# A four-stage transformer trunk on eight cores: opening loads by halves of rows, angles on VectorE, and another order of weight splits in the first feed-forward

## What was changed

At the beginning, `load_ada01` brings rows 0 to 511 of scale and shift, and then rows 512 to 1023 of both, in place of all rows of one and then of the other. `h_sums` works on 128 x 512 (shift and scale side by side), 8 dependent instructions in place of 2 chains of 8 and two joins on 128 x 256. Bytes are the same. The small loads are issued by ScalarE, so the first `ada_w` load is the first one on SyncE. The angles are computed by VectorE ahead of the sums (one fused instruction per part in place of two). `warm_up` puts 4 and 6 filler products on TensorE ahead of and behind the first `h_fold`.

In the first feed-forward the split of the next block's weights moves ahead of the activations of the step, other slots are used, splits of tiles 11 and 12 (the second block's gate-and-up tiles) come before or around its first step, and the late modulation sums are taken two at a time ahead of `rest_ft`. In front of the second feed-forward the loads have another order (`LATE_LOADS`), one split moves earlier and 18 filler products are added. One pair of row loads moves from the middle of the first feed-forward to its end.

```diff
-ADA_FIRST = [0, 0] + [1] * 19 + [0]
+ADA_FIRST = [0, 0] + [0, 2] * 9 + [0, 1]
...
-    out += [(name, idx, TW, (0, RING + 2, 2)[m] if m < 3 else (m - 3) % 4) for m, (name, idx) in enumerate(order)]
-    out += [("w_qkv", (k,), TW, slot) for k, slot in ((4, RING + 3), (5, 2))]
+    out += [(name, idx, TW, (0, RING + 2)[m] if m < 2 else (1, 2, 0, 3)[(m - 2) % 4]) for m, (name, idx) in enumerate(order)]
+    out += [("w_qkv", (k,), TW, slot) for k, slot in ((4, RING + 3), (5, RING))]
...
+LATE_LOADS = [("w", 2), ("w", 3), ("w", 1), ("w", 0), ("wo1", 1), ("wo1", 2), ("w", 4), ("w", 5), ("wo1", 3)]
...
@@ SyncE
-            sp.dma_start(cond_in[:], A["cond"]).then_inc(c_in, 16)
-            for dst, name in ((pos_i, "pos"), (freq, "freq"), (consts_in, "consts")):
-                sp.dma_start(dst[:], A[name]).then_inc(pos_in, 16)
-
             def load_ada01(j):
-                for v in range(2):
-                    q = 2 * j + v
+                for part in range(2):
+                    q = 2 * j + part
                     if q >= 4:
                         sp.wait_ge(sums_ok, q - 3)
-                    sp.dma_start(ada0[q % 4][:], A["ada_w"][0, v, :, :, j * HB:(j + 1) * HB].rearrange("k p n -> p k n"))\
-                        .then_inc(ada0_in[q % 4], 16)
+                    rows = slice(KC // 2 * part, KC // 2 * (part + 1))
+                    for v in range(2):
+                        sp.dma_start(ada0[q % 4][:, :, v, :],
+                                     A["ada_w"][0, v, rows, :, j * HB:(j + 1) * HB].rearrange("k p n -> p k n"))\
+                            .then_inc(ada0_in[q % 4], 16)
...
@@ TensorE
+            warm_up(4)
             h_fold(0)
+            warm_up(6)
...
             keep_clock(16, 5)
             h_transposes(0, 2, 4, 2)
+            keep_clock(18, 6)
             feed_forward(1)
...
@@ ScalarE, feed_forward (VectorE likewise)
                     if layer == 0 and t == 0 and 0 < b < NF:
                         split(WT["w_dn", 0, b - 1])
+                        if b + 1 < NF:
+                            split(WT["w_gu", 0, b + 1, 0])
                     if u:
                         round_ft(u - 1)
...
                     n = GN[layer]["U", u]
+                    if layer == 0 and t and 0 < b < NF - 1:
+                        split(WT["w_gu", 0, b + 1, 1])
...
                     if layer == 0:
                         if u == 0:
                             round_ht(1, 0, 2)
-                        if b + 1 < NF:
-                            split(WT["w_gu", 0, b + 1, t])
-                        elif t == 0:
+                        if b == NF - 1 and t == 0:
...
             root(0, 0)
+            split(11)
             round_ht(0, 0, 6)
+            split(12)
...
@@ VectorE
+            dve.wait_ge(pos_in, 16 * 3)
+            angles()
             dve.wait_ge(cond_ok, 1)
             h_sums(0, 0)
             h_sums(0, 1)
...
@@ GpSimd
             pool.wait_ge(ht_mm[1], 2)
-            load_rows(2)
...
             pool.dma_start(b_rows[:], A["b_qkv"][0].partition_broadcast(P)).then_inc(bias_in, 16)
+            load_rows(2)
```

More of the change, by code:

```diff
@@ L100, in weight_tiles @@
             order += [("w_dn", (0, b - 1))]
-    out += [(name, idx, TW, (0, RING + 2, 2)[m] if m < 3 else (m - 3) % 4) for m, (name, idx) in enumerate(order)]
-    out += [("w_qkv", (k,), TW, slot) for k, slot in ((4, RING + 3), (5, 2))]
+    out += [(name, idx, TW, (0, RING + 2)[m] if m < 2 else (1, 2, 0, 3)[(m - 2) % 4]) for m, (name, idx) in enumerate(order)]
+    out += [("w_qkv", (k,), TW, slot) for k, slot in ((4, RING + 3), (5, RING))]
+    order = []
     for b in range(NF + 1):
         if b < NF:
-            out += [("w_gu", (1, b, 0), TW, 0), ("w_gu", (1, b, 1), TW, 1)]
+            order += [("w_gu", (1, b, 0)), ("w_gu", (1, b, 1))]
         if b:
-            out += [("w_dn", (1, b - 1), TW, 2 if b < NF else 0)]
-    return out
+            order += [("w_dn", (1, b - 1))]
+    return out + [(name, idx, TW, m % 3) for m, (name, idx) in enumerate(order)]
 W = weight_tiles()
@@ L121 @@
 EXTRA = 3
-WO1_AFTER = {}
 FFN1 = WT["w_gu", 1, 0, 0]
@@ L127 @@
 LAND += [[4, 3, *Q_PLACES, 5][n % (RING + EXTRA)] for n in range(len(W) - FFN1)]
-WO1_AFTER.update({FFN1 + 2: 1, FFN1 + 3: 2, FFN1 + 4: 3})
+LATE_LOADS = [("w", 2), ("w", 3), ("w", 1), ("w", 0), ("wo1", 1), ("wo1", 2), ("w", 4), ("w", 5), ("wo1", 3)]
 LANDED = [LAND[:n + 1].count(LAND[n]) for n in range(len(W))]
@@ L265, in build @@
         pt_lo = at("pt_lo", [P, NB, 2 * P], F32R, 188)
-        ada0 = [at(f"ada0_{k}", [P, KC, HB], F32, 24 + 8 * k) for k in range(4)]
-        acc01 = at("acc01", [P, 2, 2, 2, HB], F32, 56)
+        ada0 = [at(f"ada0_{k}", [P, KC // 2, 2, HB], F32, 24 + 8 * k) for k in range(4)]
+        acc01 = at("acc01", [P, 2, 2 * HB], F32, 56)
         wi_raw = at("wi_raw", [P, 2, 2, INW], F32, 72)
@@ L308, in build @@
         wo1 = [at(f"wo1_{m}", [P, TW], F32, kib) for m, kib in enumerate((72, 100, 80, 92))]
-        wq_last = at("wq_last", [P, TW], F32, 112)
+        wq_last = at("wq_last", [P, TW], F32, 32)
         bo_rows = at("bo_rows", [P, D], F32, 168)
@@ L395, in load_w @@
                 elif place == RING + 1:
-                    sp.wait_ge(gu_mm, 2 * NF)
+                    sp.wait_ge(skv_mm, 2)
                 elif place == RING + 2:
@@ L467, in load_wo1 @@
                 sp.dma_start(wo1[m][:].rearrange("p (x i n) -> p x i n", x=2, i=2), src).then_inc(wo1_in[m][0], 16)
-            for n in range(len(W)):
+            for n in list(range(FFN1)) + list(range(FFN1 + 6, len(W))):
                 for s in ADA_LOADS.get(n, ()):
@@ L483, in _ @@
                     load_wo1(0)
-                if n in WO1_AFTER:
-                    load_wo1(WO1_AFTER[n])
+                    for kind, m in LATE_LOADS:
+                        load_w(FFN1 + m) if kind == "w" else load_wo1(m)
             for i in range(2):
@@ L509, in keep_clock, with warm_up @@
                               skip_group_check=True)
+            def warm_up(count):
+                for _ in range(count):
+                    pe.matmul(ps[:, 3, 0:2 * P], ident32[:], trig[:, 0:2].rearrange("p r a f -> p (r a f)"), start=True, stop=True,
+                              skip_group_check=True)
             def h_fold(j):
@@ L517, in h_fold @@
                         col = FOLD0 + 4 * j + 2 * i + v
-                        mm = pe.matmul(ps[:, 7, col:col + 1], acc01[:, j % 2, v, 0, tok(i)], ones[:, 0:1],
+                        mm = pe.matmul(ps[:, 7, col:col + 1], acc01[:, j % 2, v * HB + i * P:v * HB + i * P + P], ones[:, 0:1],
                                        start=j + i + v == 0, stop=True, skip_group_check=True)
@@ L1039, in slot_done @@
                     return (wo_used, idx[0] + 1) if idx[0] < 3 else (y_mm[1], 2)
+                if name == "w_gu" and idx == (0, NF - 1, 1):
+                    return sq_mm, 4
+                if name == "w_dn" and idx == (0, NF - 2):
+                    return y2_mm, 2 * WKV
                 if name == "w_gu":
@@ L1045, in slot_done @@
                     layer, b = idx
-                    return ff_used, 2 * NF + b + 1 if layer else 2 * b + 2 + (b == NF - 2)
-                return y2_mm, 2 * WKV
+                    return ff_used, 2 * NF + b + 1 if layer else 2 * b + 2
             def split(n):
@@ L1090, in scale_h @@
                 ins.then_inc(hhi_ok, 1)
+            act.dma_start(cond_in[:], A["cond"]).then_inc(c_in, 16)
+            for dst, name in ((pos_i, "pos"), (freq, "freq"), (consts_in, "consts")):
+                act.dma_start(dst[:], A[name]).then_inc(pos_in, 16)
             act.wait_ge(c_in, 16)
@@ L1299, in feed_forward @@
                     n = GN[layer]["U", u]
+                    if layer == 0 and t and 0 < b < NF - 1:
+                        split(WT["w_gu", 0, b + 1, 1])
                     if layer and b == NF - 1:
                         split(WT["w_dn", 1, b])
-                    if layer and b + 1 < NF:
+                    if layer and 0 < b < NF - 1:
                         split(WT["w_gu", 1, b + 1, 0])
@@ L1371, in _ @@
             keys_transposed()
-            split(WT["w_gu", 1, 0, 0])
             window_exponentials(0)
@@ L1376, in _ @@
             query_transposed(1)
+            split(WT["w_gu", 1, 0, 0])
             window_out(0)
@@ L1391, in _ @@
             root(0, 2)
+            split(WT["w_gu", 1, 1, 0])
             round_ht(0, 2, 4)
@@ L1418, in rotate, with angles @@
                 return dve.tensor_tensor(out2, tmp[2], tmp[3], ALU.add)
[L1421 to L1425, removed]
-                    dve.wait_ge(fold0_mm, j - 1)
[L1427 to L1436, removed]
+            def angles():
+                own(dve.tensor_copy(pos_f[:], pos_i[:]))
+                for t in range(2):
+                    own.tick(dve.tensor_scalar(ang[:, t * H2W:(t + 1) * H2W], freq[:, H2:H2 + H2W], pos_f[:, t:t + 1], None,
```

(57 more changed lines are left out.)

## The program it belongs to

```python
cond = jax.nn.silu(c)
for i in range(DEPTH):                                   # 2 layers
    mod = (cond @ ada_w[i] + ada_b[i])[:, None, :]       # 1024 x 6144 weights per layer
    sh_m, sc_m, g_m, sh_f, sc_f, g_f = jnp.split(mod, 6, axis=-1)
    h = x * (1.0 + sc_m) + sh_m
    y = mla_mixer(...) if i % 2 == 0 else swa_mixer(...) # latent attention, then windowed attention
    x = layer_norm(DEEPNORM_ALPHA * x + g_m * y, ln_mix_g[i], ln_mix_b[i])
    h = x * (1.0 + sc_f) + sh_f
    y = (jax.nn.silu(h @ w_gate) * (h @ w_up)) @ w_down  # 1024 -> 2816 -> 1024
    x = layer_norm(DEEPNORM_ALPHA * x + g_f * y, ln_ffn_g[i], ln_ffn_b[i])
```

## Where the time went without the edit

| What | Value |
|---|---|
| median of 3 runs | 663.09 us (661.52 to 663.23) |
| the profiled execution | 666.9 us, span of its slowest core 665.1 us |
| TensorE busy | 596.9 us, 90% of the span |
| VectorE busy | 494.4 us, 74% |
| moved by DMA | 153.48 MB, mean 231 GB/s |
| chain of waits, by engine | TensorE 55%, VectorE 18%, DMA 13% |
| TensorE busy, 550 to 590 us (start of the second feed-forward) | 36.40 of 40 us |

### One profiled run, no edit

How to read it: one execution, slowest core, us unless ns; L and a number is a source line. 1 busy time by engine, 2 the same in 40 slices (tenths; PEclk the granted TensorE clock), 3 DMA queues, 4 the chain that set the end, 5 groups by cost and what they waited for, 6 DMA issues and landing times.

```text
span 665.1 us, 8078 instructions; the slowest of 8 cores (653.6 to 665.1 us)
## 1 busy us (share of the span) xinstructions
PE 596.9 (90%) x3031; PEld 484.7 (73%) x3031; DVE 494.4 (74%) x622; ACT 311.9 (47%) x429; POOL 187.9 (28%) x188
## 2 busy tenths in 40 slices
PE   0798998989999999797989979999999997999993
PEld 0676887879999788585768758778766655877872
DVE  3988586676766776568987668886976765999886
ACT  1734545645554552532433314342424545777771
POOL 8200163869798864101112121110000000000000
PEclk9999989999999999899999979999999998999998
DMA  7999733434433583679999998997876960899970
GB/s 191 275 296 299 234 127 102 127 130 154 159 127 99 187 292 121 207 237 294 329 320 323 303 301 264 318 318 274 262 249 179 250 241 26 287 329 342 342 281 32
DMA packets 42102, 153.48 MB, mean 231 GB/s; under 512 B 4256, under 2 KB 16576, under 8 KB 32080
## 3 DMA queue, kind: packets, MB, share of 16 engines
q1 hardware_dynamic: 33488, 123.25, 57.5%
q0 software_dynamic: 8576, 29.73, 14.5%
HBM read 152.44 MB, written 0.52 MB: 230 GB/s over the span
## 4 chain that ended last, share of the span: by engine, by line
PE 55%; DVE 18%; DMA 13%; ACT 5%; issue 5%; SPq 4%; DVEq 0%; ACTq 0%
PE ps L495 14%; PE ps L497 13%; PE ps L496 13%; DMA ada_raw<-in_ada_w 7%; DVE w_lo L1407 5%; ACT w_hi L1065 3%; DMA ada<-in_ada_w 2%; PE ps L991 2%; DMA w_raw<-in_w_dn 2%; SPq L421 2%; DMA x_c<-in_xt 2%; PE ps L685 2%; PE ps L756 1%; DVE acc L1725 1%; PE ps L975 1%
## 5 line engine op out<-in xcount | busy, mean ns | idle before, releaser
L1407 DVE TENSOR_TENSOR w_lo<-w_raw,w_hi 128x2048 fp32r<-128x2048 f32 (+1 forms) x77 | 182.2, 2372 | 35.7 <-ACT w_hi L1065 35.4
L1065 ACT ACTIVATE w_hi<-w_raw 128x2048 fp32r<-128x2048 f32 (+1 forms) x77 | 144.7, 1895 | 19.7 <-PE ps L497 13.7
L495 PE MATMUL ps<-w_hi,ht_hi 128*128 128x512 f32 x280 | 115.6, 413 | 10.0 <-DVE w_lo L1407 5.4
L497 PE MATMUL ps<-w_hi,ht_lo 128*128 128x512 f32 x280 | 110.9, 396 | 0.0
L496 PE MATMUL ps<-w_lo,ht_hi 128*128 128x512 f32 x280 | 110.5, 395 | 0.0
L1980 POOL TENSOR_TENSOR acc<-acc,ada_raw 128x1024 f32<-128x1024 f32 x32 | 79.8, 2494 | 10.8 <-DMA acc<-in_ada_b 8.5
L495 PEld LDWEIGHTS ps<-w_hi,ht_hi 128*128 128x128 f32 x280 | 53.4, 191 | 22.5 <-DVE w_lo L1407 6.5
L2000 POOL DMA_DIRECT2D ada_raw<-in_ada_w x48 | 25.9, 539 | 151.0 <-DVE acc L1725 92.1
L495 PE MATMUL ps<-w_hi,ft_hi 128*128 128x512 f32 x128 | 52.7, 412 | 12.9 <-DVE w_lo L1407 9.2
L497 PEld LDWEIGHTS ps<-w_hi,ht_lo 128*128 128x128 f32 x280 | 53.4, 191 | 12.1
L496 PEld LDWEIGHTS ps<-w_lo,ht_hi 128*128 128x128 f32 x280 | 53.5, 191 | 10.9 <-issue 0.7
(11 more groups left out here) (293 smaller groups left out, 1244.9 us busy)
## 6 DMA issues: line engine op xcount, KB each, us to landing
w_raw<-in_w_gu SPq DMA_DIRECT2D x44, 1024.0 KB, 10.7
ada_raw<-in_ada_w POOLq DMA_DIRECT2D x48, 512.0 KB, 8.6
w_raw<-in_w_dn SPq DMA_DIRECT2D x22, 1024.0 KB, 10.4
ada_raw<-in_ada_w SPq DMA_DIRECT2D x32, 512.0 KB, 3.4
ada<-in_ada_w SPq DMA_DIRECT2D x8, 1024.0 KB, 14.7
w_raw<-in_w_qkv SPq DMA_DIRECT2D x5, 1024.0 KB, 6.4
w_raw<-in_w_o SPq DMA_DIRECT2D x4, 1024.0 KB, 7.6
wo<-in_w_o SPq DMA_DIRECT2D x4, 1024.0 KB, 17.7
```

Source lines behind the costliest of these rows:

```text
L495: pe.matmul(out, stat[0], mov[0], start=first, stop=False, skip_group_check=True)
L497: return pe.matmul(out, stat[1], mov[0], start=False, stop=last, skip_group_check=True)
L1065: act.activation(w_hi[SLOT[n]][:, 0:width], land[LAND[n]][:, 0:width], ACT.Copy).then_inc(w_rounded, 1)
L1407: dve.tensor_tensor(w_lo[SLOT[n]][:, 0:width], land[LAND[n]][:, 0:width], w_hi[SLOT[n]][:, 0:width].bitcast(F32), ALU.subtract).then_inc(w ...
```

## Forecast, written ahead of the run

TensorE was taken as the bound over most of the kernel, with the change acting where it idles. Sum: 663.1 - 2.5 (opening) - 5 (first feed-forward) - 0.5 (second) = 655.1 us; 8 times in 10 between 648 and 662 us.

## Measured

Faster: a run takes 0.65% less time than it did.

The kernel now takes 659.09 us in the median (663.09 before, in the same comparison); the ratio is 0.9935 with a 95% interval of 0.9915 to 0.9955, so it is some 4.3 us faster. The time lies in the range that was given, 4.1 us above the forecast.

A forecast was written before the change was run, and what follows sets the result against it.

The forecast's parts named there:

- The opening brings 2.5 us: Opening: first block's factors come some 4 us earlier, of which 2.5 us counts at the end of the latent product.
- the angles move into VectorE's idle 10.44 us and cost nothing: Opening: VectorE begins its sums only at 10.44 us, so computing the angles there before them adds 0 us.
- DMA has no spare time, so an earlier start counts only in part: Latent product: DMA share is 0.97 with the same bytes, so only 2 to 3 of some 4 us count.
- 5 of the 13.2 us of waits for weights go: First feed-forward: splitting the next block's tiles ahead of the activations removes 5 of TensorE's 13.2 us waiting for low halves.
- a wait in a stretch with a DMA share of 1.00 is for bytes: First feed-forward, 300 to 420 us: DMA is at 1.00 and 0.96, and a wait that is for bytes stays.
- The second feed-forward gives 0.5 us by earlier splits and filler: Second feed-forward's start: earlier first splits and filler products take perhaps 0.5 us from 3.6 us of idle time.
- A split ahead of ready activations holds them back: First feed-forward: 9 waits each grow 1 us and the opening gives nothing, about 672 us; slower overall given 0.10.

## Afterwards

### Why the prediction was right, and where it was wrong

**The main cause of the measured outcome** is the earlier place of the next block's weight splits in the first feed-forward. With only those put back, that stage took 217.7 us in place of 210.5, TensorE's waits for low halves of weights in it 7.6 us a core in place of 0.9, and the undisturbed core spans rose from 652.7 to 659.6 us, above the 657.4 of the kernel before. It is not enough by itself: with the first feed-forward's changes alone the spans were 657.1 us, against 656.1 of before in the same comparison, since the window attention behind it took 78.4 us in place of 72.2. With the changes around the second feed-forward added (another order and other slots for its loads, two splits moved, 18 filler products) they were 651.7 us. Which of these it needs was not run apart.

- **The forecast** was 655 us, faster. Measured were 659.09 us against 663.09, ratio 0.9935 (0.9915 to 0.9955): the right direction, half of the gain. That the time lies in the range is in part luck: the first feed-forward's term was too small, the opening's did not come, and what the stages between did was not in the sum.
- **"The opening brings 2.5 us."** This step failed. The change as built brought nothing: with the opening alone put back the kernel had a ratio of 0.9924 (0.9896 to 0.9952), beside 0.9935 with it. I argued that the first modulation load goes out 2 us earlier, which it did, and that the first block's factors come 4 us earlier, which they did not: the latent product began at 28.6 us in place of 25.3. The sentence that broke it was that the angles move into VectorE's idle 10.44 us and cost nothing. That idle time could be used only once positions and frequencies had landed, and the change had also moved these small loads to another queue, beside the large ones: they landed at 10.98 us. So the angles, 5 us of them, pushed the sums to 15.85 us, 5.4 later than before. Then the filler products held the sum over partitions from 21.9 to 24.7 us, as the trace shows (not tested by itself). With the small loads ahead of the large ones the latent product began at 23.6 us and ended at 73.7, 2.2 us before the changed kernel's but only 0.9 to 1.7 before that of four executions with the old opening. So even for the opening that I had in mind 2.5 us was too much. What softened the loss are the filler products: before, TensorE ran the first 6 to 14 matmuls of the product at the lower clock level (0.63 us for 128x512, in place of 0.39), and behind the fillers none, on any core, which is some 2 us (read from the traces; the fillers were not run by themselves).
- **"DMA has no spare time, so an earlier start counts only in part."** This held for the early start and not for the late one. With the small loads first the latent product began 5.2 us earlier and ended 2.2 us earlier, with waits of 3.8 us for its input in place of 2.0. In the change as built it began 3.3 us later than before, at 28.0 to 30.1 us, and took 47.1 us on all eight cores, at a DMA share of 0.85 to 0.90: there the end followed the start in full, and transfers did not set it. That it still ended only 0.5 us later than before is due to the higher clock level at its beginning and 0.5 us less idle time, and not to transfers. What the wider sums give by themselves was not run.
- **"5 of the 13.2 us of waits for weights go."** The mechanism was right and the size too low: 8.3 us went out of the stage, and 7.8 of 9.7 us of these waits in the mean over the cores (13.2 was the slowest core alone). I held that a wait in a stretch with a DMA share of 1.00 is for bytes. Much of it was for order: at a share of 0.99 to 1.00 DMA then moved 336 GB/s in place of 319 in 300 to 350 us, in the mean over the cores. A weight that is split earlier frees its landing place earlier, and the next load starts earlier; that this is how the rate rose is argued from the traces and was not run by itself.
- **What the sum left out: the window attention.** I counted each stage's gain as a gain of the kernel. With only the first feed-forward changed, the attention behind it took 78.4 us, in place of 72.2 before; with the changes around the second feed-forward too it took 70.7 and 75.2 in two executions of one kernel. In the first of these two kernels ScalarE waited 2.3 to 5.4 us on every core for a weight of the next stage, which it rounds ahead of the exponentials, and in no other kernel; VectorE's waits for the output weights, up to 5.6 us there, were as long in one execution of the second and so are not the difference. In the change as built the attention took 72.8 us in place of 71.3; as one kernel's executions differ by more, it is open whether that 1.5 us was given back.
- **"The second feed-forward gives 0.5 us by earlier splits and filler."** The stage gave 2.1 us, but not by that: it took 97.3 us also with its own lines as before. The granted clock there was 0.999 after and 0.988 before over 550 to 645 us, which would be about 1 us of 97; the rest stays open, as the kernel before was profiled only once. The 18 filler products took 2.39 us where TensorE had waited 2.2 us for its input, so they turned idle time into busy time and moved nothing.
- **"A split ahead of ready activations holds them back", the way to slower.** It is there, 2.8 us of waits for rounded activations in place of 0.5, and small beside the 8 us. With the late modulation sums back in their old place it was 1.3 us, and the spans, 651.5 us, were no longer than the changed kernel's.

The stage sum of the two traces, 7.7 us, is more than the 4.3 us measured; about 3 of it is the choice of executions, as the undisturbed spans over all executions show (4.7 us).

### What to carry to other kernels

Each engine's list is one line of waits: before you put work into an idle stretch, ask when its operands land, and if the same edit moves their loads, ask again. The gain of a stage is not yet a gain of the kernel: look at what the next stage waits for, here, as the traces suggest, a weight that ScalarE's list rounds too early, before you add it up. Compare a stage with a second execution of the same kernel before you explain 2 us of it: here one stage moved by 4.5 us with nothing changed. A DMA share of 1.00 does not say that the waits in it are for bandwidth; the GB/s of the stretch tell how much is left.

### What the runs showed of the hardware that I had not expected

A load of 2 KB took 8.8 to 10.8 us from issue to landing on the eight cores beside four large loads on another queue, and 2.5 to 3.6 us before, ahead of them; its size says nothing of its time once the engines are taken. And a stretch in which DMA was busy all of its time, at 319 GB/s in the mean over the cores, still had 17 GB/s in it: the busy share did not change as the rate rose to 336. The filler products ahead of the latent product took away 6 to 14 matmuls at the lower clock level on every core, which is worth some 2 us, and cost about as much at the start: they held the sum over partitions back by 1.8 to 2.8 us.
